# Forming part of the split weights on GpSimd instead of VectorE while the DeltaNet recurrence runs

**Trace summary.** How to read it: one execution, slowest core, us unless ns; L and a number is a source line. 1 busy time by engine, 2 the same in 40 slices (tenths; PEclk the granted TensorE clock), 3 DMA queues, 4 the chain that set the end, 5 groups by cost and what they waited for, 6 DMA issues and landing times.

```text
span 3025.1 us, 36677 instructions
## 1 busy us (share of the span) xinstructions
PE 2994.7 (99%) x14964; PEld 2559.4 (85%) x14964; DVE 1794.0 (59%) x2310; ACT 1531.2 (51%) x2371; POOL 7.9 (0%) x10
## 2 busy tenths in 40 slices
PE   8999999999999999999999999999999999999999
PEld 7878888888888888998888888888999888888887
DVE  5776665665555555856765445555665666545554
ACT  6654435655556545645455444445554446444442
POOL 0000000000000000000000000000000000000000
PEclk9999999999999999999999999999999999999999
DMA  8543233566554656645445556556555445555654
GB/s 290 175 164 105 80 99 107 159 214 225 178 167 154 206 182 210 196 128 179 163 158 197 193 193 222 193 182 204 190 160 164 163 160 174 195 195 195 215 189 153
DMA packets 273431, 534.89 MB, mean 177 GB/s; under 512 B 8912, under 2 KB 50000, under 8 KB 271216
## 3 DMA queue, kind: packets, MB, share of 16 engines
q1 hardware_dynamic: 269552, 511.33, 51.2%
q10 hardware_dynamic: 3712, 21.23, 1.8%
HBM read 523.09 MB, written 9.44 MB: 176 GB/s over the span
## 4 chain that ended last, share of the span: by engine, by line
PE 94%; DVE 3%; ACT 2%; DVEq 1%; issue 0%; DMA 0%; ACTq 0%; SPq 0%
PE acc L377 28%; PE acc L379 28%; PE acc L378 28%; PE tb L678 2%; DVE w_lo L340 1%; PE tb L883 1%; PE tb L2284 1%; PE tb L893 1%; ACT w_hi L330 1%; DVE c_out L779 0%; PE tb L1167 0%; PE tb L2171 0%; PE tb L2159 0%; PE tb L2157 0%; PE tb L887 0%
## 5 line engine op out<-in xcount | busy, mean ns | idle before, releaser
L340 DVE TENSOR_TENSOR w_lo<-raw,w_hi 128x1024 fp32r<-128x1024 f32 (+3 forms) x1008 | 1140.4, 1169 | 616.3 <-ACT w_hi L330 605.9
L330 ACT ACTIVATE w_hi<-raw 128x1024 fp32r<-128x1024 f32 (+3 forms) x1008 | 986.3, 1016 | 551.3 <-PE acc L379 524.1
L377 PE MATMUL acc<-w_hi,x_hi 128*128 128x512 f32 (+4 forms) x2880 | 1119.8, 389 | 0.0
L379 PE MATMUL acc<-w_hi,x_lo 128*128 128x512 f32 (+4 forms) x2880 | 1086.2, 377 | 0.0
L378 PE MATMUL acc<-w_lo,x_hi 128*128 128x512 f32 (+4 forms) x2880 | 1083.9, 376 | 0.0
L379 PEld LDWEIGHTS acc<-w_hi,x_lo 128*128 128x128 f32 x2880 | 541.4, 188 | 92.3
L377 PEld LDWEIGHTS acc<-w_hi,x_hi 128*128 128x128 f32 x2880 | 542.7, 188 | 84.6 <-issue 1.3
L378 PEld LDWEIGHTS acc<-w_lo,x_hi 128*128 128x128 f32 x2880 | 543.1, 189 | 84.0
L377 PE MATMUL acc<-w_hi,mB_hi 128*128 128x512 f32 x256 | 100.6, 393 | 0.0
L379 PE MATMUL acc<-w_hi,mB_lo 128*128 128x512 f32 x256 | 99.8, 390 | 0.0
L378 PE MATMUL acc<-w_lo,mB_hi 128*128 128x512 f32 x256 | 99.7, 389 | 0.0
(11 more groups left out here) (486 smaller groups left out, 3390.3 us busy)
## 6 DMA issues: line engine op xcount, KB each, us to landing
raw<-in_h_w_in SPq DMA_DIRECT2D x184, 1024.0 KB, 4.9
raw<-in_o_w_in SPq DMA_DIRECT2D x56, 1024.0 KB, 5.0
raw<-in_e_w_in SPq DMA_DIRECT2D x48, 1024.0 KB, 5.0
raw<-in_h_w_branch SPq DMA_DIRECT2D x48, 1024.0 KB, 4.9
raw<-in_h_w_out SPq DMA_DIRECT2D x32, 1024.0 KB, 5.0
raw<-in_h_w_in SPq DMA_DIRECT2D x40, 768.0 KB, 4.2
raw<-in_e_w_out SPq DMA_DIRECT2D x16, 1024.0 KB, 5.0
raw<-in_o_w_out SPq DMA_DIRECT2D x16, 1024.0 KB, 5.0
```

The lines of the kernel that those rows point to most:

```text
L330: act.activation(k.w_hi[:, a % HI_SLOTS, rows, :width], k.raw[:, a % SLOTS, rows, :width], ACT.Copy).then_inc(k.hi_ready, 1)
L340: e.tensor_tensor(k.w_lo[:, a % SLOTS, rows, :width], k.raw[:, a % SLOTS, rows, :width], k.w_hi[:, a % HI_SLOTS, rows, :width].bitcast(F32 ...
L377: pe.matmul(out, x_hi[:, tok], wh, start=first, stop=False)
L379: mm = pe.matmul(out, x_lo[:, tok], wh, start=False, stop=last)
```

**Old kernel.**

| | us |
|---|---|
| median of 3 runs | 3027.26 (3026.67 to 3027.37) |
| the profiled execution | 3026.99 |
| its span, first to last instruction | 3025.1 |
| PE busy | 2994.7 |
| DVE busy | 1794.0 |
| ACT busy | 1531.2 |
| POOL busy | 7.9 |
| DeltaNet stage (224 to 500 us of the span), PE busy | 264.3 of 276 |

**Computes.**

```
h = rmsnorm(x, ln_g)
proj = h @ w_in                  # 256 x 2048 times 2048 x 7192
na_qkv, na_gate, dn_qkv, dn_gate, dn_ba, mem_q, mem_gate = split_cols(proj, ...)
...
v_new = u_c - einsum(w_c, S)                      # DeltaNet, chunk by chunk, both directions
o = einsum(qd_c, S) + einsum(qk_c, v_new)
S = S * ge + einsum(kd_c, v_new)
...
return x + concatenate([na_o, dn_o, mem_o]) @ w_out
```

**Patch.** A second pair, `LO_SHARED = ('dve', 'pool')`, is given to the chunks N (5 chunks), MQ and MG of the even layer: quads 36 to 63, 28 in all, 24 of 512 columns and 4 of 256. Their second half of `w_lo` is formed by GpSimd; GpSimd's list begins with `pool_quads` and goes on with `pool_bias`. The quads before and after are as they were.

```
+LO_SHARED = ('dve', 'pool')
...
     k.dn_start = 4 * len(k.quads)
+    k.lo_engine = LO_SHARED
     c["N"] = add(k, w, 0, 4, x, into(k.na, 0), **a)
     c["N"] += add(k, w, 2048, 1, x, into(k.na, 16, 2), width=256, **a)
     c["MQ"] = add(k, w, BA_COL + BA, 1, x, into(k.mq4, 0), **a)
     c["MG"] = add(k, w, BA_COL + BA + 512, 1, x, into(k.mg, 0), **a)
+    k.lo_engine = LO_ENGINE
     c["DG"] = add(k, w, 5376 + BA, 1, x, into(k.dgate, 0), **a)
...
         @block.gpsimd
         def _(pool):
+            pool_quads(k, pool)
             pool_bias(k, pool)
```

**Forecast.** PE bounds the kernel; only its 10.8 us of DeltaNet-stage waits for VectorE can be won. Terms 3.6 + 1.2 + 1.3 + 1.0 + 0.4 - 1.6 = +5.9 us on 3026.99 gave 3032.9, stated as 3032.5; range 3020 to 3041.

**After the run.** The kernel needs nearly the same time, 0.15% more.

| | before | after |
|---|---|---|
| median, us | 3027.07 (3026.29 to 3028.17, 17 runs) | 3032.82 (3029.18 to 3034.48, 17 runs) |
| ratio to before | | 1.0015, 95% interval 1.0008 to 1.0022 |
| the profiled execution, its span | 3026.99, 3025.1 | 3033.93, 3032.1 |

The change makes the kernel slower, by 0.1 to 0.2%. The 17 times of after are not one group: eight lie from 3029.18 to 3029.97, at a mean granted clock of 0.999, and nine from 3032.82 to 3034.48, at 0.996 or 0.997. The median happens to lie at the edge of the upper group; the profiled execution belongs to that group.

What follows compares the result with a forecast made beforehand.

Steps and rivals of the forecast that it cites:

- turns, with GpSimd first: DeltaNet stage: VectorE instructions with two SBUF tensors wait for GpSimd's whole instruction; 3029 to 3036, chance 0.40.
- The rival of a slow GpSimd: GpSimd needs clearly more than 2.5 us per half; at 3.5 us the sum is +14 us, 3041; chance 0.2.
- The sum of the stops: All places in the DeltaNet stage where PE's waits for VectorE grow or shrink, together +5.9 us.
- the gains: Quads 40, 49, 56, 62, a step from `tb` right behind: four PE waits go, -1.6 us.
- The places with a two-SBUF instruction right behind: Quads 39, 43, 47, PE already waiting: VectorE begins 1.2 us later at each, +3.6 us.
- Quads 50 and 63: Two-SBUF instruction right behind, but PE was not waiting: 1.2 - 0.6 each, +1.2 us.
- 46 and 57: Quads where a step from `tb` comes between: +0.9 and +0.4, together +1.3 us.
- Quad 59: Line 998 comes after ScalarE's copy, ahead of VectorE's own half, and waits for GpSimd: +1.0 us.
- Quads 38, 39 and 60: Quads 38 and 60, PE's slack nearly covers it: +0.4 us; quad 39, held two-SBUF instruction: +1.2 us.
- other 16 quads: The remaining quads, where VectorE was idle afterwards: 0 us.
- GpSimd costs VectorE nothing: Rival: the overlaps are chance and GpSimd's work does not hold VectorE; -7.1 us, 3019.9; chance 0.13.
- VectorE keeps the port: Rival: turns, but VectorE goes on if its next instruction is right behind; -1.3 us, 3025.7; chance 0.22.

Runs made afterwards that it cites:

- the copy run: Changed kernel, but each of GpSimd's 28 halves is a plain copy of raw into w_lo, one SBUF tensor in; 3020.24 us, ratio 0.9977.
- the run with that one half: Changed kernel, but GpSimd forms only the second half of quad 39, all others stay on VectorE; 3029.86 us, ratio 1.0009.
- The run with the ten losing quads: Changed kernel, but GpSimd forms only the second halves of quads 38, 39, 43, 46, 47, 50, 57, 59, 60, 63; 3036.18 us, ratio 1.0028.
- the run with the five winning quads: Changed kernel, but GpSimd forms only the second halves of quads 40, 42, 49, 56 and 62; 3025.10 us, ratio 0.9995.
- the run without the second halves: Changed kernel, but nobody forms the second halves of quads 36 to 63; TensorE takes w_hi in place of w_lo; 3017.95 us, ratio 0.9969.
- the run with the second half behind the visit: Kernel before, but VectorE forms the second half behind the DeltaNet visit's own instructions, GpSimd untouched; 3026.39 us, ratio 0.9996.

**Why the prediction was right, and where only by luck.**

**The mechanism was right: turns, with GpSimd first.** What bounds the change is the waits of PE for VectorE; GpSimd and a VectorE instruction with two SBUF tensors take turns; GpSimd, asked first, goes first; what reads PSUM passes. The row that had been missing, a long overlap, is there at most of the 28 halves now. By the rule that I cited, the Trainium skill's exclusive lock in SBUF — State Buffer ("SBUF: two separate sides"), the trace agrees over whole instructions of 2.44 us, and the copy run shows it with one tensor in on GpSimd's side, which the rule as I put it leaves open.

**GpSimd's time** was 2.47 us at the median, 2.39 where nothing disturbed it; 2.57 had been the high side and 2.5 was taken. The estimate from the Trainium skill's GPSIMD Engine Reference (section 3.1), some 2.3, was as near from below. The rival of a slow GpSimd falls.

**The sum of the stops was too high: +5.9, measured +3.0.** The losses had 7.5 and measured 5.8, the gains had 1.6 and measured 2.8. Term by term:

- The places with a two-SBUF instruction right behind had 1.2 each and measured 1.04 to 1.06 (quad 39 from the run with that one half). At quad 39 GpSimd's end came 2.52 us behind the copy's and not 2.57, and a held instruction ends 1.08 us after its turn comes, though it is recorded with 1.22 when it runs free.
- Quads 50 and 63 had 0.6 each and measured 0.37; 46 and 57 had 1.3 together and measured 0.66. The same two differences explain most of it at quad 46. The run with the ten losing quads, where PE was less late by then, has nearly the same values (0.38, 0.38, 0.57, 0.12).
- Quad 59 had 1.0 and measured 0.42: in the trace of after, ScalarE's second copy there ends at 450.66, and line 1001 starts ahead of it, at 450.40; the order of the two had turned. In the run with the ten losing quads it had not, and the place costs 0.84.
- Quads 38, 39 and 60 had 1.6 and measured 1.88, of which 39 alone is 1.04: the held instruction at quad 38 delayed ScalarE's next step and with it ScalarE's copy of quad 39, a path through a third engine that I had priced only in passing. Quad 60 cost nothing.
- The gains had the recorded gaps, 1.6, and each stop that went gave 0.27 us more than its gap (see the rivals).

The "other 16 quads" of the prediction are 14, as 14 are named; this changes no sum.

**The term that was missing is the clock.** Three half-clock stretches cost 3.8 us in the profiled execution. The step "the stage's idle time of PE up from 11.7 to about 17 us" measured 276.00 - 261.12 = 14.9 us; the rest of the loss is PE busy at half speed. So that the 3032.5 of the forecast is 0.3 from the median is luck, two errors that cancel: 2.9 us too much for the stops, 3.8 us too little for the clock. The times fit this: the eight runs at a clock of 0.999, that of before, take 3029.2 to 3030.0, about +2.5, and the nine at 0.996 or 0.997 come to +6 to +7. No run of the lower group was traced; that it lacks the three stretches is an estimate from its clock, since three stretches of 3.4 us at half speed (4 us at a mean of 0.57) take 0.0017 off the mean.

**The rivals.** "GpSimd costs VectorE nothing" was priced at -7.1 and would have been -9.1. The difference is that a stop costs more than its recorded gap. The timeline of PE at quad 40 in the kernel before, and at the same matmuls in the run with the five winning quads, where this stop is gone:

```profile
249.78 0.39 PE L378 MATMUL acc<-w_lo,x_hi 128*128 128x512 f32 x1
250.00 0.39 PE L379 MATMUL acc<-w_hi,x_lo 128*128 128x512 f32 x1
250.67 0.38 PE L883 MATMUL tb<-dn,dn 128*128 128x128 f32 x1 [0.28 <-DVE dn L1031]
...
248.86 0.39 PE L381 MATMUL acc<-w_lo,x_hi 128*128 128x512 f32 x1
249.09 0.40 PE L382 MATMUL acc<-w_hi,x_lo 128*128 128x512 f32 x1
249.32 0.83 PE L888 MATMUL tb<-dn,dn 128*128 128x128 f32 x6
```

Without a stop these matmuls start 0.23 us apart, though each is recorded with 0.39, so the record of the last one covers 0.16 us of the stop; and the first behind the stop takes 0.38 us in place of 0.27. The stop cost 0.54 us where its gap says 0.28. Quads 49, 56 and 62 of that run show the same 0.26 or 0.27 on top of their gaps. In the run without the second halves 8 of the 13 waits are gone and others are shorter, together 6.8 us of gaps: 6.8 + 8 x 0.27 = 9.0, against 9.1 measured. "VectorE keeps the port" is excluded at quad 39, where line 1090 had followed right behind VectorE's own half and still had to wait.

**What to carry to other kernels.**

Before work goes from VectorE to GpSimd, look at what stands *behind* each moved instruction in VectorE's list: if it reads two tensors from SBUF, it waits for GpSimd's whole instruction, here twice as long as the one that was saved; if one of its operands is in PSUM, it is not held here. Where only an engine's order is late, moving the work to an idle place in the same engine's list gives more than a second engine (here -9.3 us against +5.8), and "right behind the urgent step" is not such a place when two urgent chains alternate. Price a stop of TensorE with more than its recorded gap: 0.27 us for each one here, and the slower matmuls that may come behind a longer one.

**What the runs showed of the hardware that I had not expected.**

- Stops of PE of 2 to 3 us are followed by half clock in some executions and not in others: a stop of 2.08 us at 429 us had none behind it in the profile of before, and one of 2.1 us had in the profile with the five winning quads. Over all twelve profiles, six of the 15 stops of 2.0 to 3.0 us in the stage have it (the longest without is 2.96 us, in the run with the second half behind the visit); the four of 3.2 to 4.1 us all have it, and so does the one of 3.1 us near 196 us in each profile. What decides it stays open. One stretch of 3.4 us costs 0.8 to 1.6 us here, least where it only eats into the next wait for VectorE (behind quad 39).
- The start of a held instruction is recorded before it has its turn, so a lock shows as a long instruction (3.38 us in place of 1.22) and not as idle time. In the list of waits it appears nowhere; the busy time of VectorE went up with 28 instructions fewer.
- The turn passes after every instruction, in both directions: two pieces on GpSimd (1.38 us for the first at quad 39) let VectorE in between them, and 5.6 us came back, part of it half clock that did not come.
